# Attention scores of two neighbouring blocks chosen into one 128-wide row, with own instruction orders for the first and last chunks

**Profiler page.** The page is one execution under the profiler, slowest core; times in us unless marked ns, Lnnn a source line. Parts: engine busy times, 40 slices in busy tenths (PEclk is TensorE's granted clock), DMA queues, the critical chain, the costliest instruction groups (busy, mean ns, idle before and its releaser), DMA issues.

```text
span 1421.8 us, 33770 instructions; the slowest of 8 cores (1416.3 to 1421.8 us)
## 1 busy us (share of the span) xinstructions
PE 1288.5 (91%) x9216; PEld 738.1 (52%) x9216; DVE 961.5 (68%) x2092; ACT 1022.4 (72%) x2212; POOL 447.6 (31%) x608
## 2 busy tenths in 40 slices
...
GB/s 150 159 172 164 163 159 161 165 156 158 142 149 192 166 181 175 162 171 157 173 157 176 153 192 166 161 170 144 179 190 153 149 164 179 178 132 144 202 148 163
DMA packets 64036, 233.71 MB, mean 164 GB/s; under 512 B 7152, under 2 KB 7152, under 8 KB 63856
## 3 DMA queue, kind: packets, MB, share of 16 engines
...
q0 software_dynamic: 5680, 20.45, 11.4%
...
## 4 chain that ended last, share of the span: by engine, by line
PE 74%; DMA 10%; DVE 6%; issue 5%; ACT 4%; another core or an unknown queue 1%; POOL 0%; DVEq 0%; SPq 0%; ACTq 0%; POOLq 0%
PE bk L323 48%; PE bk L448 8%; DMA wring<-scr 6%; PE bk L332 5%; DMA xt<-x 4%; PE bk L396 3%; PE sbk L384 2%; PE bk L357 2%; PE bk L412 2%; DVE cacc L663 1%; ACT probs L594 1%; PE bk L368 1%; PE bk L370 1%; DVE SC L721 1%; PE bk L422 1%
## 5 line engine op out<-in xcount | busy, mean ns | idle before, releaser
L323 PE MATMUL bk<-hT,wring 128*128 128x512 bf16 x2688 | 623.9, 385 | 34.8 <-DMA wring<-scr 26.9
L323 PEld LDWEIGHTS bk<-hT,wring 128*128 128x128 bf16 x2688 | 258.2, 99 | 339.7 <-issue 65.3
L594 ACT ACTIVATE probs<-SC,nm 128x257 bf16<-128x257 f32 x512 | 254.6, 508 | 0.2
L721 DVE CUSTOM_DVE_ANT_0 SC<-sbk,dmask_sb,dc 128x256 f32<-128x256 f32 x512 | 216.7, 479 | 35.3 <-PE sbk L384 25.0
L663 DVE SCALAR_TENSOR_TENSOR cacc<-xr,pv,cacc 128x512 f32<-128x512 f32 x192 | 178.3, 929 | 64.3 <-POOL xr L808 33.5
L825 POOL TENSOR_TENSOR e<-At 128x512 f32<-128x512 f32 x64 | 69.4, 1085 | 276.4 <-ACT At L545 276.2
L601 ACT ACTIVATE PT<-bk 128x1024 bf16<-128x1024 bf16 x128 | 130.6, 1021 | 14.6 <-PE bk L396 14.6
L845 POOL TENSOR_TENSOR mrg<-Mt 128x512 bf16<-128x512 f32 x64 | 93.5, 1460 | 138.2 <-DVE Mt L748 138.2
L618 ACT ACTIVATE Mt<-bk,dc 128x512 f32<-128x512 f32 x128 | 82.9, 685 | 73.7 <-PE bk L323 73.7
L332 PE MATMUL bk<-wring,hT 128*128 128x256 bf16 x1024 | 123.7, 278 | 11.6 <-DMA wring<-scr 11.6
L448 PE MATMUL bk<-wring,mrg 128*128 128x256 bf16 x1024 | 120.5, 275 | 2.7 <-POOL mrg L845 2.6
...
## 6 DMA issues: line engine op xcount, KB each, us to landing
...
```

The costliest lines, as they stand in the source:

```text
L323: ins = e.matmul(bank(key)[:], lhsT=ws[:, d, j * 128:(j + 1) * 128], rhs=rhs[:, d, :], start=(d == 0), stop=(d == 7))
L594: e.activation(out=P(H)[:, k, 0:257], in_=SC[s][:, k, :], func=AF.Exp, scale=-1.0, bias=nm[s][:, k:k + 1], accum_out=den[U % 2][:, c:c + 1 ...
L721: e.tensor_tensor_reduce(out=SC[s][:, k, 0:256], in0=SB[k // 2][:, k % 2 * 256:(k % 2 + 1) * 256], in1=msk, scale=-SLOPES[head(p, h, k)], ...
```

**Old kernel.**

| What | Value |
|---|---|
| Median of 3 runs | 1,423.85 us (1,423.3 to 1,424.69) |
| Time of the profiled execution | 1,423.82 us |
| Its span, slowest core (others from 1,416.3) | 1,421.8 us |
| TensorE (PE) busy | 1,288.5 us, 91% |
| ScalarE (ACT) busy | 1,022.4 us, 72% |
| VectorE (DVE) busy | 961.5 us, 68% |
| GpSimd (POOL) busy | 447.6 us, 31% |
| Chain that ended last | PE 74%, DMA 10%, DVE 6%, issue 5%, ACT 4% |

**Task.**

```python
h = rms_norm(x, pre_norm_g)
rnn_x, rnn_gate, q, k, v, attn_gate, merge_logits = split(h @ w_in)
y_rnn = rg_lru(causal_depthwise_conv(rnn_x))             # gated linear recurrence
br_rnn = (y_rnn * silu(rnn_gate)) @ w_rnn_out
# sliding window attention, blocks of 128, left neighbour and own block
scores = einsum("bnqhgd,bnkhd->bnhgqk", qb, kw) * scale  # 128 x 256 per block and head
scores = where((dist >= 0) & (dist < 128), scores - slopes * dist, -1e30)
m = maximum(max(scores), sink)
p = exp(scores - m); denom = sum(p) + exp(sink - m)
br_attn = ((p / denom) @ v * silu(attn_gate)) @ w_attn_out
g_rnn, g_attn = split(sigmoid(merge_logits + b_gate))
out = x + rms_norm((g_rnn * br_rnn + g_attn * br_attn) @ w_out, post_norm_g)
```

**Modification.** The scores of both blocks are still computed. A predicated copy on VectorE now writes, within PSUM, the own block's score over the left neighbour's wherever k <= q, and the reduction, the exponential and the transposes then work on 128 columns where they had 256. After the transpose, two products with triangles of zeros and ones (`tri`), on VectorE in place of ScalarE's copy, write the two halves of PT, so PV is as before. The tables: the first call runs chunks 0 and 1 and the begin of chunk 2 in an order of its own, the last chunk has its own too, and the ones between have new orders. Conversions of weights (`C`, one piece each, 38 of them) are words of GpSimd's table. Phase T moves from ScalarE's tables to VectorE's. `dmask` shrinks from 256 to 128 columns, with the distance modulo 128; chunk 0's first block has its own mask, as before.

```diff
+FIRST_TENSOR = """
+    LX0 LX1 Ft0 LD0 Ft1 LX2 LX3 LX0+ Ft2 Ft3 K0 Q0 LX1+ RX0 Q1 RX1 Q2 Ft0+ LX2+ S0 GA0 RX2 Q3 RG0 S1 S2 T0 K1 GA1 S3 RG1 V0 LR0 T1
+    V1 T2 S4 AG0 S5 T3 AG1 PV0 LX3+ Q4 Q5 S6 YT0 RX3 S7 GA2 PV1 T4 Q6 T5 YT1 Ft1+ AG2 T6 Q7 RX4 GA3 S8 T7 PV2 RG2 AG3 S9 T8 YT2 RX5
+    S10 Ft2+ AG4 T9 AG5 S11 PV3 ML0 AG6 Ft3+ PV4 S12 T10 AG7 K0+ Q0+ YT3 S13 RG3 YT4 Q1+ T11 RX6 T12 RX7 S14 LX0++ GA4 RG4 GA5 PV5
+    ML1 S15 Q2+ YT5 K1+ RG5 T13 Q3+ RX0+ S0+ RX1+ Q4+ GA6 T14 PV6 GA7 S1+ T15 Q5+ RG6 YT6 PV7 RG7 AG0+ S2+ AG1+ RX2+ YT7 Q6+ V0+ S3+
+    RX3+ Q7+ GA0+ AG2+ V1+ GA1+ T0+ T1+ S4+ AG3+ MO0 PV0+ S5+ T2+ T3+ MO1 S6+ ML2 T4+ RG0+ ML3 PV1+ S7+ MO2 LX1++ YT0+ ML4 GA2+ RG1+
...
+FIRST_GPSIMD = """
+    Fq0 C0 C1 Fq1 Fq2 Fq3 C2 C3 C4 C5 C6 C7 C8 RX0 CV0 Fq0+ CV1 RX1 C9 Fq1+ CV2 GA0 C10 GA1 RX2 C11 C12 C13 RS0 CV3 RX3 C14 C15 C16
+    Fq2+ Fq3+ KP0 GA2 GA3 C17 CV4 CV5 RX4 C18 RS1 C19 C20 RX5 RX6 C21 C22 GA4 CV6 C23 KP1 GA5 CV7 RX7 RS2 C24 GA6 RX0+ CV0+ VP0 C25
+    GA7 C26 C27 C28 CV1+ RX1+ RS3 MO0 CV2+ CV3+ GA0+ C29 C30 GA1+ RX2+ RX3+ MO1 Fq0++ C31 MO2 RS0+ GA2+ RX4+ GA3+ CV4+ C32 Fq1++ C33
+    C34 C35 C36 C37 MO3
...
-    for n in range(-2, nch + 3):
-        for word in table:
+    for words, n in [(first, 0)] + [(period, n) for n in range(2, nch - 1)] + [(last, nch - 1)]:
+        for word in words:
...
-                    for kb in range(2):
-                        c0 = ((i // 2 * 2 + kb) * 2 + i % 2) * 128
-                        ins = e.transpose(bb[:, c0:c0 + 128], P(H)[:, i, kb * 128:(kb + 1) * 128], ident[:])
+                    ins = e.transpose(bb[:, i * 128:(i + 1) * 128], P(H)[:, i, 0:128], ident[:])
...
-                        e.activation(out=P(H)[:, k, 0:257], in_=SC[s][:, k, :], func=AF.Exp, scale=-1.0, bias=nm[s][:, k:k + 1],
+                        e.activation(out=P(H)[:, k, 0:129], in_=SC[s][:, k, :], func=AF.Exp, scale=-1.0, bias=nm[s][:, k:k + 1],
                                      accum_out=den[U % 2][:, c:c + 1]).then_inc(S["ex"], 1)
-                elif ph == "T":
...
-                    e.activation(out=PT(U)[:, :, h * 256:(h + 1) * 256],
-                                 in_=bank(("T", ch, i))[:].bitcast(BF16).rearrange("p (a b) -> p a b", a=4),
-                                 func=AF.Identity).then_inc(freed(("T", ch, i)), 1)
...
+                    for r in range(2):
+
+                        sc = SB[r][:].rearrange("p (j b k) -> p j b k", j=2, b=2)
+                        e.wait_ge(S["s_full"], 2 * H + r + 1)
+                        e.copy_predicated(out=sc[:, :, 0, :], mask=selm[:], data=sc[:, :, 1, :]).then_inc(S["sel"], 1)
                     for k in range(4):
                         hd = 8 * p + 4 * h + k
-                        e.wait_ge(S["s_full"], 2 * H + k // 2 + 1)
-                        e.tensor_tensor_reduce(out=SC[s][:, k, 0:256], in0=SB[k // 2][:, k % 2 * 256:(k % 2 + 1) * 256], in1=msk,
+                        e.wait_ge(S["sel"], 2 * H + k // 2 + 1)
+                        e.tensor_tensor_reduce(out=SC[s][:, k, 0:128], in0=SB[k // 2][:, k % 2 * 256:k % 2 * 256 + 128], in1=msk,
...
+                elif ph == "T":
...
+                    for kb in range(2):
+                        ins = e.tensor_tensor(out=PT(U)[:, kb::2, h * 256:(h + 1) * 256].rearrange("p r (j q) -> p r j q", j=2),
+                                              in0=bank(("T", ch, i))[:].bitcast(BF16)[:, 0:512].rearrange("p (r j q) -> p r j q", r=2, j=2),
+                                              in1=tri[:, kb:kb + 1, :].rearrange("p (r j) q -> p r j q", r=1).broadcast_to([128, 2, 2, 128]),
+                                              op=ALU.mult)
+                    ins.then_inc(freed(("T", ch, i)), 1)
...
-            convert(4)
...
+                if ph == "C":
+                    p = pieces[i]
+                    e.dma_start(out=scr[p, :, 0:2048], in_=wP[p].rearrange("p a b -> p (a b)")).then_inc(S["cast%d" % p], 16)
...
-                    if ch == 0:
-                        convert(begun + 9)
```

More of the change, by code:

```diff
@@ L39 @@
 P_K, P_Q, P_V, P_RX, P_AG, P_RG, P_ML, P_MO, P_O = 0, 1, 5, 6, 10, 14, 18, 26, 34
-SEMS = """setup_v setup_a identf ident tiles bank0 bank1 bank2 bank3 bank4 bank5
+SEMS = """setup_v setup_a setup_m identf ident tiles bank0 bank1 bank2 bank3 bank4 bank5
  ld_pv ld_gpre ld_gpost ld_dmask ld_wga ld_wgx
@@ L45 @@
  xrh cst cv0 cva cvb_ cv cvb a e2 w hm u y hst tg ygr
- agt s_full stt ex rc snk yg kprev vprev
+ agt s_full sel stt ex rc snk yg kprev vprev
  mrg osq ssr ssr1 ssr2 ob""".split() + ["cast%d" % i for i in range(NP)]
@@ L51, in head @@
     return 8 * p + 4 * (i // 2) + 2 * h + i % 2
-TENSOR = """
[L58 to L62, removed]
+FIRST_TENSOR = """
[4 more added lines that the diff above has]
+    RX3+ Q7+ GA0+ AG2+ V1+ GA1+ T0+ T1+ S4+ AG3+ MO0 PV0+ S5+ T2+ T3+ MO1 S6+ ML2 T4+ RG0+ ML3 PV1+ S7+ MO2 LX1++ YT0+ ML4 GA2+ RG1+
+    MO3 GA3+ T5+ MO4 LX2++ RG2+ RX4+ T6+ YT1+ S8+ RG3+ RX5+ S9+ T7+ PV2+ ML5 YT2+ MO5 ML6 S10+ ML7 PV3+ AG4+ GA4+ T8+ S11+ RX6+ T9+
+    Ft0++ MO6 AG5+ YT3+ S12+ RG4+ RX7+ GA5+ Ft1++ S13+ AG6+ AG7+ RG5+ PV4+ MO7 LX3++ LD1 S14+ T10+ LR1 ML0+ YT4+ LX0+++ Ft2++ GA6+
+    O0 O1 O2 T11+ O3 O4 Ft3++ O5 GA7+ O6 T12+ PV5+ S15+ LR2
@@ new lines @@
+""".split()
+TENSOR = """
+    T13- O7-- RG6- K0 Q0 RX0 Q1 RX1 PV6- Q2 S0 YT5- RG7- T14- Q3 K1 T15- ML1- LR3-- LX1+ S1 ST0-- PV7- V0 YT6- S2 V1 GA0 T0 S3 AG0
+    Q4 RG0 YT7- Q5 S4 AG1 T1 AG2 RX2 RX3 T2 AG3 LR0- MO0- T3 ST1-- S5 PV0 GA1 MO1- RX4 PV1 RG1 ML2- S6 ML3- GA2 T4 RX5 S7 MO2- T5
+    RG2 S8 Q6 ST2-- PV2 YT0 Q7 LX2+ LR1- MO3- GA3 ML4- S9 RG3 T6 MO4- ML5- LX3+ T7 YT1 S10 MO5- ML6- YT2 T8 ST3-- S11 GA4 PV3 T9
+    ML7- RX6 RX7 RG4 AG4 YT3 Ft0+ MO6- GA5 S12 PV4 AG5 MO7- S13 Ft1+ T10 RG5 AG6 AG7 Ft2+ ML0 YT4 O0- S14 LR2- GA6 O1- T11 LX0++ O2-
+    O3- O4- Ft3+ O5- GA7 O6- T12 S15 PV5
@@ new lines @@
+""".split()
+LAST_TENSOR = """
+    K0 O7-- RG6- T13- RX0 RX1 PV6- Q0 T14- T15- Q1 YT5- RG7- K1 S0 PV7- Q2 Q3 ML1- YT6- YT7- S1 RX2 AG0 S2 Q4 AG1 ST0-- T0 RX3 S3 V0
+    V1 GA0 Q5 T1 S4 GA1 T2 AG2 MO0- AG3 S5 RG0 PV0 LR3-- T3 RG1 Q6 S6 MO1- T4 ML2- ML3- PV1 Q7 GA2 ST1-- RX4 T5 S7 MO2- YT0 RX5 T6
+    RG2 S8 PV2 GA3 MO3- S9 T7 ML4- RG3 YT1 S10 MO4- ST2-- PV3 T8 ML5- MO5- RX6 S11 AG4 T9 AG5 YT2 T10 ML6- PV4 S12 GA4 YT3 RG4 RG5
+    S13 AG6 T11 RX7 S14 GA5 AG7 MO6- YT4 T12 LR0- PV5 S15 ML7- LR1- MO7- T13 ML0 O0- YT5 GA6 ST3-- ST0- RG6 PV6 T14 O1- O2- T15 RG7
+    O3- YT6 O4- LR2- GA7 O5- LR3- O6- PV7 LR0 ML1 YT7 ST1- O7- ML2 MO0 ML3 MO1 ML4 MO2 MO3 ML5 ST2- MO4 ML6 ST3- MO5 MO6 ML7 LR1 MO7
+    O0 LR2 ST0 O1 ST1 O2 LR3 O3 O4 O5 ST2 ST3 O6 O7
@@ new lines @@
+""".split()
+FIRST_SCALAR = """
+    Fq0 Fq1 Ft0 Fq2 Ft1 Ft2 Fq3 Ft3 Q0 Fq0+ RX0 RX1 K0 CB0 Q1 RX2 Q2 GA0 CB1 RG0 Ft0+ Q3 S0 S1 K1 S2 Fq1+ RG1 GA1 V0 S3 V1 AG0 RS0
+    AG1 Q4 S4 CB2 Fq2+ Q5 S5 YT0 RX3 GA2 S6 Q6 CB3 Ft1+ AG2 RX4 Q7 YT1 S7 GA3 S8 RG2 YT2 AG3 Fq3+ S9 RX5 Ft2+ AG4 AG5 S10 RS1 ML0
+    AG6 Ft3+ CB4 S11 AG7 S12 YT3 Q0+ RG3 YT4 K0+ CB5 RX6 Q1+ GA4 RG4 RX7 GA5 S13 ML1 RS2 CB6 Q2+ S14 RG5 YT5 K1+ Q3+ S15 RX0+ RX1+
+    Q4+ CB7 GA6 S0+ Q5+ GA7 RG6 YT6 S1+ RG7 AG0+ AG1+ RS3 S2+ YT7 CB0+ RX2+ CB1+ Q6+ Q7+ RX3+ V0+ AG2+ GA0+ V1+ AG3+ GA1+ S3+ S4+
+    S5+ Fq0++ ML2 RG0+ ML3 RS0+ CB2+ S6+ YT0+ ML4 RG1+ CB3+ GA2+ GA3+ S7+ RG2+ YT1+ RG3+ RX4+ RX5+ Fq1++ YT2+ S8+ ML5 S9+ RS1+ CB4+
+    ML6 ML7 AG4+ CB5+ GA4+ RX6+ Ft0++ Fq2++ S10+ AG5+ S11+ RG4+ YT3+ GA5+ RX7+ Ft1++ AG6+ AG7+ RG5+ RS2+ CB6+ ML0+ Ft2++ YT4+ CB7+
+    O0 Fq3++ GA6+ O1 O2 S12+ O3 O4 S13+ O5 Ft3++ GA7+ O6 RS3+ O7 RG6+ K0++ RX0++ S14+ RX1++ Q0++ Q1++ S15+ Q2++ S0++ RG7+ YT5+ Q3++
+    ML1+ K1++
@@ L63 @@
 """.split()
 SCALAR = """
[L66 to L69, removed]
+    S1 Fq0+ CB0 YT6- V0 AG0 V1 GA0 Q4 Fq1+ YT7- S2 RG0 AG1 Q5 CB1 AG2 RX2 RX3 AG3 S3 GA1 CB2 RS0 RG1 S4 ML2- RX4 ML3- GA2 S5 RX5 RG2
@@ new lines @@
+    Q6 CB3 YT0 S6 Q7 S7 GA3 RS1 CB4 RG3 ML4- S8 S9 ML5- YT1 ML6- YT2 GA4 S10 RX6 ML7- RG4 RX7 S11 AG4 YT3 Ft0+ CB5 CB6 GA5 AG5 Fq2+
+    Fq3+ RS2 RG5 Ft1+ AG6 AG7 Ft2+ ML0 YT4 O0- S12 O1- GA6 O2- O3- CB7 S13 O4- O5- Ft3+ O6- GA7 K0+ RG6 O7- S14 RX0+ S15 RX1+ Q0+
+    Q1+ RS3 RG7 YT5 Q2+ Q3+ S0+ K1+ ML1
+""".split()
+LAST_SCALAR = """
+    AG0 CB0 YT6- CB1 YT7- S1 AG1 RX2 S2 V0 Q4 RX3 V1 GA0 S3 Q5 GA1 AG2 AG3 RS0 RG0 S4 Q6 RG1 S5 ML2- CB2 ML3- Q7 S6 GA2 YT0 RX4 RX5
+    CB3 S7 RG2 GA3 S8 RS1 S9 RG3 ML4- YT1 ML5- S10 CB4 AG4 RX6 YT2 AG5 S11 ML6- GA4 S12 CB5 RG4 RG5 YT3 AG6 GA5 AG7 RX7 CB6 S13 YT4
+    ML7- RS2 S14 ML0 YT5 O0- S15 RG6 GA6 O1- CB7 O2- RG7 YT6 O3- GA7 O4- O5- O6- RS3 O7- YT7 ML1 ML2 ML3 ML4 ML5 ML6 ML7 O0 O1 O2 O3
+    O4 O5 O6 O7
@@ new lines @@
+""".split()
+FIRST_VECTOR = """
+    Fh0 Fh1 Fh2 Fh3 CV0 Fh0+ CV1 S0 S1 RG0 T0 S2 S3 RG1 GA0 S4 CV2 T1 AG0 T2 Fh1+ PV0 S5 RY0 T3 AG1 S6 PV1 GA1 T4 T5 CV3 RY1 S7 T6
+    AG2 Fh2+ S8 PV2 S9 T7 RG2 GA2 T8 GA3 AG3 S10 T9 AG4 PV3 Fh3+ CV4 AG5 S11 S12 AG6 PV4 T10 RY2 AG7 CV5 S13 RG3 T11 T12 RY3 S14 GA4
```

(84 more changed lines are left out.)

39 lines of the change are left out of this document (16 added, 23 removed).

**Outcome.** Run time stayed within half a per cent, down by 0.42%.

| What | Before | After |
|---|---|---|
| Median of 8 runs each | 1,423.47 us | 1,418.39 us |
| Ratio after to before, with its 95% interval | | 0.9958 (0.9941 to 0.9975) |
| Time of the profiled execution | 1,423.82 us | 1,420.09 us |
| Its span, slowest core | 1,421.8 us | 1,418.6 us |
| Spans of the cores | 1,416.3 to 1,421.8 us | 1,402.6 to 1,418.6 us |

The change makes the kernel 0.4% faster. The forecast was 1,361 us, 4.4% faster, with a range from 1,325 to 1,400 us.

What follows compares the result with a forecast made beforehand. The prediction took TensorE to set the pace from 280 to 1,280 us, with VectorE just fitting. From 1,424 us it took 15 for the chunks, 45 for the start and 3 for the end: 1,361 us, range 1,325 to 1,400 us.

Steps and rivals of the forecast that it cites:

- the start: First 280 us: x loaded first, conversions spread, projections interleaved; a gain of 45 of the 113 us TensorE loses.
- the middle chunks: Steady stretch, 280 to 1,280 us: about half of 5 us won a chunk, over six chunks, 15 us.
- VectorE's 149 us: VectorE's predicted share of a steady chunk, up from 122 us in 160 us; almost no slack against TensorE.
- TensorE's 155 us: Time TensorE would need for a steady chunk after the change.
- the 5 us gain: TensorE's saving in each of eight chunks from halving the transposes; only about half was counted, over six chunks.
- VectorE's price list: VectorE's added and removed operations, priced by existing rows: net 217 us more, 27 us a chunk.
- The predicated copies: On VectorE: 256 copies of 256 elements at about 423 ns, 108 us more.
- The reductions: On VectorE: 512 reductions lose 128 elements each at about 1 ns an element, 68 us less.
- The products: On VectorE: 256 products of 512 elements from PSUM at the 692 ns of yo, 177 us more.
- The transposes: On TensorE: halving the 1,024 transposes, which cost 80.0 us, saves 40 us, about 5 us a chunk.
- The end: Last 142 us, where TensorE lacks about 16 us: may give 3 us.

**Why the prediction was wrong.**

The forecast was 1,361 us and the kernel took 1,418.39 us. The direction came right only because the start gave more than the middle chunks lost: they became longer, where they were to become shorter.

**The main cause.** A middle chunk became longer, not shorter: 163.6 us in place of 157.9, where the forecast had it at about 155.4. (Once a chunk, when its attention is done, GpSimd copies the last block of V for the next chunk. A middle chunk is a quarter of the time from that copy in chunk 1 to that in chunk 5, as the median of the cores.) On the slowest cores four such chunks lost 24 us where the forecast had 10 us won. That is 34 of the 60 us by which their gain, 3.2 us in place of 63, fell short; the start is 13 of it and the stretch after chunk 5 another 13. TensorE has less to do, but waits for VectorE. Two things make up the loss. With one word of VectorE's order moved (score tile 5 ahead of the convolution) the chunk takes 160.4 us and the kernel is 1.6% faster than before, ratio 0.9843. That place had cost TensorE a hole of 2.97 us, and then 6.8 us at the lower clock, which is worth about 3.4 us. The rest goes at least in part with VectorE's added work: with that word moved, the chunk is 158.5 us without the predicated copies, 160.4 us with them and 165.1 us with each of them doubled. In the old tables the new computation also makes the chunk 163.0 us, and the kernel 2.3% slower, so a bad word in the new tables isn't all of it.

**The step that failed** is the one from VectorE's busy time to the pace. The prediction let TensorE keep the pace, because VectorE's 149 us would just fit into TensorE's 155 us, and took off half of the 5 us gain for the want of slack. VectorE's busy time was in fact smaller, 511.81 us in 640 us, or 128 us in 160 us, and the chunk still grew. Busy for 80% of the time, VectorE was already late where it counted: it took up score tile 5 at 586.11 us, 13 us after the scores were there, because the convolution, the gates and the merge stand in one line with the new copies and products, and TensorE has one pair of score banks and must have them back. Busy share told nothing of that.

**VectorE's price list.** The predicated copies were sized at 108 us and took 96.8 us (423 ns each by the mean). The reductions were to lose 68 us and went from 216.7 to 149.1 us, which is 67.6 us. The products were priced by an f32 read of 512 elements from PSUM, 692 ns, 177 us in all; in bf16 they took 417 ns by the mean and 95.7 us. VectorE's whole busy time rose by 100 us (961.5 to 1,061.4 us) and not by 217. So the price was more than twice what came, and the chunk grew all the same. The Trainium skill, page "VectorE: DVE Perf Modes", section "Why PSUM operands drop a tier", says that an operand in PSUM leaves the first doubled rate to 16-bit data and only the plain rate to fp32. The trace agrees with it, by 417 ns for bf16 beside 692 ns for f32 at the same 512 elements. The table of that page of the Trainium skill, section "The perf-mode tier table", gives the two-tensor operation the plain rate with any PSUM operand; here the measurement differs, and it decides.

**The transposes.** They were to give back 40 us, half of 80.0 us. The 512 that are left take 50.2 us of TensorE's busy time, so they gave back about 30 us. ScalarE's busy time fell by 166 us (1,022.4 to 856.0 us), but TensorE's waits for ScalarE in the trace before, from 260 to 1,422 us, came to only 1.7 us. No run tries that relief by itself.

**The start** came closest. The forecast was a gain of 45 us from loading x first, spreading the conversions of the weights over two chunks and placing chunk 1's projections between chunk 0's. The copy at the end of chunk 1's attention comes 36 us earlier than before (412.5 to 376.7 us), and 41 us earlier than with the new computation under the old tables and the old start (417.7 us). The trace is in line with the reason given, though no run takes its three parts apart: the conversions' share of the first 280 us fell from 57.7% to 49.0%, and TensorE did 189.64 us of work there in place of 167.28.

**The end** was to give 3 us. From chunk 5's copy to the end the kernel takes 379.2 us in place of 374.3 (medians), so it lost 5 us where the forecast had 8 us won, the 3 us and two of its six chunks. This stretch holds chunk 6 and the last chunk's own order; no run tells them apart.

**The slowest core.** The medians of the cores' spans fell by 9.4 us (1,418.3 to 1,408.9 us), the slowest core's by only 3.2 us, since the cores now end between 1,402.6 and 1,418.6 us, in place of 1,416.3 and 1,421.8 us. Chunk 1's copy already differs by 11 us between the slowest core and the one that ends first (382.38 and 371.22 us). What sets the cores apart at the start was not tried.

**What stays open.** Without the predicated copies and with the word moved, the chunk is 158.5 us, still 3 us above the forecast's 155.4. TensorE's longest waits in that run, by the medians of the cores over four chunks, are for what ScalarE writes: the convolution's input (6.0 us), the transposed hidden state (3.4 us) and the merge gates (2.4 us). Loads of weights add 0 to 9.1 us, by the core. A second word moved, in ScalarE's order, took most of the wait for the convolution's input away and left the time as it was (ratio 0.9840 beside 0.9843). The added copies also hold the score banks longer, and no run put such work elsewhere in VectorE's order, so the price of the work and that of its place aren't told apart. Whether a better order of all engines would reach 155 us, or whether the products hold it up as the copies do, was not tried.
